# The ranking of the next unit's keys, one step later in a unit

## The diff under test

In all units but the first, the two parts that rank the lists of keys run after steps 1 and 2 in place of 0 and 1; the sums, the rest and the indices follow in steps 3, 4 and 5 in place of 2, 3 and 4. The first unit, whose parts stand in steps 2 to 5, keeps its order. Steps are counted from 0 here; the parts themselves and all other work are as they were.

```diff
                     if u + 1 < NU:
-                        first = 0 if u else 2
+                        first = 1 if u else 2
                         if g in (first, first + 1):
                             rank_keys(u + 1, g - first)
                         if g == (first + 2 if u else 3):
                             rank_sums(u + 1)
                         if g == (first + 3 if u else 4):
                             rank_rest(u + 1)
                         if g == (first + 4 if u else 5):
                             rank_ids(u + 1)
```

## The computation

```python
s1, i1 = lax.top_k(scores[:, :, :, 0, :], PEER_TOPK)
s2, i2 = lax.top_k(scores[:, :, :, 1, :], PEER_TOPK)
cand = (s1[..., :, None] + s2[..., None, :]).reshape(B, S, PEER_HEADS, PEER_TOPK * PEER_TOPK)
top_s, top_c = lax.top_k(cand, PEER_TOPK)
ids = (jnp.take_along_axis(i1, top_c // PEER_TOPK, axis=-1) * PEER_N_KEYS
       + jnp.take_along_axis(i2, top_c % PEER_TOPK, axis=-1))
gates = jax.nn.softmax(top_s, axis=-1).astype(x.dtype)
...
h = jnp.einsum('thkd,td->thk', ue, xb)
act = gb * jax.nn.gelu(h, approximate=False)
return jnp.einsum('thk,thkd->td', act, ve)
```

## Where the time went without the edit

| what | value |
|---|---|
| time, median of 3 runs | 1428.03 us (1425.72 to 1432.64) |
| profiled execution: time, span | 1430.31 us, 1428.6 us |
| busy: TensorE, VectorE, ScalarE, GpSimd | 79%, 75%, 66%, 39% |
| gathers' queue: data, share of the 16 DMA engines | 536.90 MB, 89.9% |
| HBM read over the span | 580.69 MB, 408 GB/s with the writes |
| chain that ended last: the gathers' DMA, VectorE | 47%, 18% |
| VectorE waits for gathered rows | 256.0 us, 262 times |
| GpSimd waits for VectorE's reductions | 527.8 us, 306 times |

### Its profile

One profiled execution on the slowest core, in us unless ns is written; L12 is line 12 of the kernel. 1 busy time (PEld: TensorE's weight loads), 2 busy tenths in 40 slices (PEclk: granted clock), 3 DMA queues, 4 the chain that ended last, 5 costly groups with the idle time before them and its releaser, 6 DMA issues.

```text
span 1428.6 us, 19360 instructions
## 1 busy us (share of the span) xinstructions
PE 1132.4 (79%) x6804; PEld 882.6 (62%) x6804; DVE 1078.3 (75%) x2602; ACT 936.5 (66%) x1613; POOL 562.6 (39%) x535
## 2 busy tenths in 40 slices
PE   9999999988689877796646988877658776776666
PEld 4567777666676666675645557755556565555555
DVE  1488777668778886688757668888887788878867
ACT  2245677679878888766636666567666766667563
POOL 1044344334544344445324334444334343434341
PEclk9999999999889989899778987888788888888778
DMA  9799999999999999999999999999999999999994
GB/s 356 277 387 423 419 426 394 425 423 426 414 426 404 426 422 424 426 426 421 427 428 426 425 426 409 416 408 426 427 427 404 425 427 426 428 426 427 426 425 148
DMA packets 89787, 584.06 MB, mean 409 GB/s; under 512 B 9709, under 2 KB 15253, under 8 KB 22490
## 3 DMA queue, kind: packets, MB, share of 16 engines
q0 software_dynamic: 74288, 536.90, 89.9%
q1 hardware_dynamic: 15402, 45.92, 8.2%
HBM read 580.69 MB, written 2.10 MB: 408 GB/s over the span
## 4 chain that ended last, share of the span: by engine, by line
DMA 47%; PE 22%; DVE 18%; issue 7%; ACT 4%; POOL 2%; POOLq 0%; DVEq 0%; ACTq 0%
DMA arena<-in_uv,ids 47%; DVE arena L1819 9%; PE ps L1187 6%; PE ps L1082 2%; PE ps L1006 2%; PE ps L872 2%; POOL arena L658 2%; ACT arena L1445 2%; PE ps L702 1%; PE ps L692 1%; PE ps L685 1%; ACT actv L1438 1%; PE ps L949 0%; PE ps L942 0%; PE ps L769 0%
## 5 line engine op out<-in xcount | busy, mean ns | idle before, releaser
L658 POOL DMA_INDIRECT arena<-in_uv,ids x512 | 549.1, 1073 | 802.9 <-DVE hid L1819 527.8
L1187 PE MATMUL ps<-ident,arena 128*128 128x128 f32 x4076 | 613.9, 310 | 278.2 <-ACT arena L1445 277.1
L1187 PEld LDWEIGHTS ps<-ident,arena 128*128 128x128 f32 x4076 | 535.3, 160 | 378.2 <-ACT arena L1445 336.8
L1819 DVE CUSTOM_DVE_ANT_1 arena<-arena 128x1024 f32<-128x1024 f32 x384 | 468.4, 1224 | 195.4 <-DMA arena<-in_uv,ids 192.2
L1445 ACT ACTIVATE arena<-arena,actv 128x1024 f32<-128x1024 f32 x511 | 554.2, 1131 | 0.2
L1435 ACT ACTIVATE gel<-hid 128x2 f32<-128x2 f32 (+1 forms) x257 | 52.1, 203 | 378.6 <-DVE hid L1819 378.1
L1819 DVE CUSTOM_DVE_ANT_0 arena<-arena 128x1024 f32<-128x1024 f32 x128 | 155.5, 1225 | 64.9 <-DMA arena<-in_uv,ids 63.8
L1438 ACT ACTIVATE actv<-gel,gates 128x1 f32<-128x1 f32 x511 | 122.9, 287 | 8.4
L872 PE MATMUL ps<-arena 128*128 128x128 f32 x992 | 120.1, 281 | 0.0
L872 PEld LDWEIGHTS ps<-arena 128*128 128x128 f32 x992 | 118.0, 198 | 0.0
L1006 PE MATMUL ps<-arena 128*128 128x384 f32 x192 | 65.9, 486 | 0.0
(11 more groups left out here) (268 smaller groups left out, 1004.8 us busy)
## 6 DMA issues: line engine op xcount, KB each, us to landing
arena<-in_wq SPq DMA_DIRECT2D x10, 1024.0 KB, 9.3
arena<-in_uv,ids POOLq DMA_INDIRECT x519, 10.4
arena<-in_w_out SPq DMA_DIRECT2D x2, 2048.0 KB, 12.3
arena<-in_w_gate SPq DMA_DIRECT2D x1, 4096.0 KB, 16.8
arena<-in_w_out SPq DMA_DIRECT2D x3, 1024.0 KB, 13.9
arena<-in_w_k SPq DMA_DIRECT2D x4, 512.0 KB, 7.6
arena<-in_w_q SPq DMA_DIRECT2D x2, 1024.0 KB, 10.1
arena<-in_w_v SPq DMA_DIRECT2D x2, 1024.0 KB, 10.2
```

Source lines behind the costliest of these rows:

```text
L658: nc.gpsimd.indirect_dma_start(out=row(u, c)[:, 0:n], out_offset=None, in_=a["uv"][:, :], in_offset=bass.IndirectOffsetOnAxis(ap=ids[:, u ...
L1187: i = mm(ps[:, run_bank(r) + k // 4, (k % 4) * P:(k % 4 + 1) * P], row(u, c)[:, D + k * P:D + (k + 1) * P], ident[:, :], is_transpose=True ...
L1819: v.tensor_tensor_reduce(out=r, in0=r, in1=x1[t], scale=1.0, scalar=0.0, op0=ALU.mult, op1=ALU.add, accum_out=hid[:, i, c:c + 1]).then_inc ...
```

## Measured

Change in run time: +0.32%.

The changed kernel takes 1433.72 us (median of 20 runs, 1429.34 to 1439.39), the kernel before 1428.30 us in as many runs beside it (1425.72 to 1435.52). The two medians differ by 5.4 us (0.38%). The ratio measured with its interval is 1.0032, 1.0022 to 1.0043 at 95%; it isn't the quotient of the two medians, which is 1.0038. Either way the kernel is slower, clear of noise, by less than half a per cent.

A forecast was written before the change was run, and what follows sets the result against it. The prediction took the gathers to bound the kernel. Later first gathers meant 30 x 2.3 us = 70 us of postponement, of which a few us show past the queue: 1430 us, between 1422 and 1442.

The forecast's parts named there:

- The gathers bound the kernel, at 2.46 us each: From the second unit to the last but one, DMA engines are busy 1.01 of the time; each 1.05 MB gather takes about 2.46 us.
- The hold is moved, not added, but one more gather falls under it: The ranking's last part moves behind row 12: next unit's first gather issues some 2.3 us later, row 11's reduction is freed.
- The queue covers this, 9.8 us of transfers against 2.3 us, or 3.6 us where the sum of a run of units stands in the same step: After row 12, up to 9.8 us of queued transfers hide the 2.3 or 3.6 us delay; a few of 70 us show.
- The way to the other side: VectorE already late at that step; half of 2.3 us shows per unit, 30 x 1.2 = 35 us, 1463 us; slower: chance 0.25.
- The exponential of the gates has the scaling of two rows ahead of it: The exponential now waits for indices written in its own step, but two rows' scaling precedes it; almost nothing expected on the path.

## Review

### Why the prediction was right about the size and where it went wrong

The forecast was 1430 us, between 1422 and 1442, as a postponement of the gathers that their queue covers but for a few us. The measured 1433.72 us lies in that range, and 5.4 us are a few. But it is a slowdown clear of noise (ratio 1.0032), and it comes from a step that I had called covered. Both sizes in that step were wrong in the direction that costs, so that the time stayed in the range partly by luck: with the ranking moved by two steps in place of one, the kernel took 1547.11 us.

Below, the rows of a unit are numbered 1 to 16, step 5 is the one of rows 11 and 12, and VectorE holds a row while it does other work before reducing it. Means are over 29 units of a trace.

**Main cause.** The last part of the ranking (2.34 us, which writes the indices of the next unit's 16 gathers) moved from step 4, where VectorE had almost nothing else to do, into step 5, where other work of the layer already held back the thirteenth row by 1.47 us per unit on the mean. Together they hold it 3.59 us, up to 6.0 us; the longest mean hold before was 2.43 us. The unit's first gather waits for the indices, and the second for row 13, so their issue falls behind: the first goes out 2.71 us after its row's reduction in place of 1.07 us, and GpSimd waits 80.3 us for indices where it waited 3.4 us. With that part alone moved, the kernel took 1433.41 us (ratio 1.0036), the whole slowdown. That a late issue costs by itself is shown by another kernel: with VectorE untouched and only the first gather held for one more row, the ratio was 1.0054. That a hold of this length costs elsewhere too: with the last part left in step 4 but lengthened by 1.17 us, so that the hold there became 3.62 us, it was 1.0062. With the other work of step 5 put off by one step, the ratio was 1.0013 (0.9998 to 1.0029), less than in the change, but not clear of it.

**"The gathers bound the kernel, at 2.46 us each": right.** The DMA engines are busy for 1.01 of the two long stretches before and after; the rate falls from 426 and 427 to 423 and 420 GB/s. The Trainium skill, "DMA: Bandwidth & Descriptors", section Specifications, gives 435 GB/s as the ceiling of the fabric between the DMA engines of a core and SBUF; the 427 GB/s of this trace lie just under it.

**"The hold is moved, not added, but one more gather falls under it": right in sum, wrong in the place of the relief.** I had put the delay of the first gather at 2.3 us; it was 1.6 us on the mean (2.71 less 1.07). But that gather is not the whole of it: with its index written early, it went out as promptly as before (1.10 us), the gap passed to the second gather (4.47 us between the two issues), and the ratio stayed 1.0033. In return I had expected row 11 to be free of its hold. It isn't: the part before the last moved into step 4 in the last part's place, and the hold of row 11 went from 2.43 to 2.27 us only. What fell was the hold of row 3, from 2.07 to 0.43 us.

**"The queue covers this, 9.8 us of transfers against 2.3 us, or 3.6 us where the sum of a run of units stands in the same step": right for the most part, and the step that failed in both its sizes.** Most of the delay was covered: the first gather of a unit, issued 1.6 us later, landed 8.8 us after its issue on the mean in place of 10.4 us, so at nearly the same time; of 30 x 1.6 = 48 us of delay 5.4 us showed. The hold was mis-sized: I had counted the sum of a run, which stands in step 5 in three units only, and not the background of that step, which makes 3.59 us the mean and not the exception. And the cover was mis-sized. When a unit's first gather was issued, the gather before it needed 7.9 us more to land on the mean of the kernel before, not 9.8 us, and 6.3 us in the change, 4.8 us in the worst unit. Nor was all of that free, as a gather takes time before it moves anything: with the whole ranking two steps later, the queue ran dry (61 GB/s in one stretch of 4 us), and the gather issued then moved its first byte after 2.4 us and was there after 6.2 us. An estimate from these numbers, made after the result: rate is lost where the gather before has less than about 4.9 us to go, the 2.4 us and one gather's own 2.46 us. Of the 464 gathers of 29 units, 7 were issued with less than that before the change, 10 in it and with the last part alone moved, 20 with step 5's other work put between its two rows (ratio 1.0097), 23 with the whole ranking late but its last part (1.0171) and 60 with the ranking two steps later; the other kernels stand between, 12 to 16 for ratios of 1.0033 to 1.0065, except that of ratio 1.0013, with 7. The Trainium skill, "DMA: Bandwidth & Descriptors", section Bandwidth, lists 6.15 us for a transfer of 1 MB, 341 GB/s, and 425 GB/s at 16 MB. The 6.2 us here are close to that but not the same thing: the page leaves the issuing out, and without its 2.4 us the gather of this trace took 3.8 us.

**The way to the other side, "the queue is down to a gather or two", 1463 us: it didn't come so.** At the issue of a unit's first gather 3.7 others were under way on the mean before, and 3.0 in the change, and 5.4 us over 30 units are 0.18 us of each, not 1.2 us.

**"The exponential of the gates has the scaling of two rows ahead of it": right.** ScalarE waits for indices no more than before (10.3 us, once, in the first unit in both), and VectorE's wait for the exponential went from 4.9 to 1.5 us.

**What stays open.** How the 5.4 us divide between the late indices and the held row 13: the kernel with step 5's other work put off and the change overlap in their intervals. The largest mean spacing of two issues orders the kernels only roughly: before it was 3.52 us and in the change 3.94 us; 4.61 us with the indices alone late cost 1.0036, 4.29 us with the key lists alone late 1.0065. That putting step 5's other work between its two rows made it worse (1.0097) fits the spacing, which grew to 4.82 us; but GpSimd also waited 221.2 us for TensorE's sums there, against 174.2 us in the change, and no run separates the two. The limit of 4.9 us is an estimate that no run tested.

### What to carry to other kernels

Where a queue of transfers bounds a kernel, an engine that is idle 256 us in total may still have no room in one step: count, for each place where its work releases the next transfer, all that stands between two releases, and compare it with what the queue still holds at that moment, less the time that a new transfer takes before it moves anything, not with the whole queue. Before a piece of work is moved to another step, list what that step already carries in most rounds, the small background pieces too, and what moves into the place that it leaves. A move that adds nothing in sum can cost by joining two short holds into a long one.

### What the runs showed of the hardware that was not expected

The median gather of 1.05 MB lands 10.4 us after its issue with about four under way, and its row could be reduced after 6.2 us when nothing was ahead of it, far from a quarter of 10.4 us; 2.4 us of the 6.2 us passed before its first byte moved. And the loss grows steeply with the delay: moving the ranking by one step cost 0.32%, by two steps 8.2%, with the DMA engines at a share of 0.15 for four microseconds at a change of units.
